# A mixture-of-experts layer on one core: router tail reordered, first expert's slots released in halves, last three experts loaded by pieces

### Which function is being tuned?

```python
# x (1, 256, 1024) f32, one layer
def moe_ffn(h, w_router, b_router, w1, b1, w2, b2):        # h = rms_norm(x, ln2), 256 tokens
    logits = h @ w_router + b_router                        # 32 experts
    top_vals, top_idx = lax.top_k(logits, 4)
    gates = softmax(top_vals)
    # each expert e gets the tokens that chose it
    ...
    hb = xb @ w1[e] + b1[e]                                 # w1[e]: 1024 x 2048 f32
    x_glu = minimum(hb[:, ::2], 7.0)
    x_lin = clip(hb[:, 1::2], -7.0, 7.0)
    act = x_glu * sigmoid(1.702 * x_glu) * (x_lin + 1.0)
    y = act @ w2[e] + b2[e]                                 # w2[e]: 1024 x 1024 f32
    ...                                                     # out[token] += gate * y

def reference(...):
    x = mixer_sublayer(x, ...)      # h @ w_in; RWKV-7, dilated and memory attention; x + mixed @ w_out
    return x + moe_ffn(rms_norm(x, ln2), ...)
```

### What does the change do?

- Router tail: VectorE finds the first half's positions after the second sum of squares instead of after quarter 6, and makes all parts of the last quarter before it ranks. TensorE gathers the first half after the last routing, into bank 2 instead of bank 5 (which `up` also writes). It turns one half of the biases before and one after `count_before(1)`. ScalarE copies two of the eight column blocks first, and the first `up` waits for these alone.
- The biases `b1` and `b2` are asked for by SyncE, between its sixth and seventh chunk, instead of by GpSimd.
- Six chunks (those that refill what the first expert has used) are loaded in two halves each, the first half after half of the slot was used. Before, only the first of them was.
- The loop runs one group less; five experts (27 to 31) are written out, and the last three (29 to 31) are loaded chunk by chunk. The last three chunks of all are loaded in halves as before.

```diff
@@ -65,11 +65,12 @@
 HI = 5
 SLOTS = HI + LO // 2 + 1
 GROUP = 3
-LOOPED = E // GROUP
+LOOPED = E // GROUP - 1
 SINGLE = 2
+HALVES = 6
 
 GROUP_LOADS = ((0, 2), (2, 2), (4, 1), (5, 1), (6, 2), (8, 2), (10, 1), (11, 1), (12, 2), (14, 2), (16, 1), (17, 1))
-TAIL_LOADS = ((0, 2), (2, 2), (4, 1), (5, 1), (6, 2), (8, 1), (9, 1), (10, 1), (11, 1))
+TAIL_LOADS = ((0, 2), (2, 2), (4, 1), (5, 1), (6, 2), (8, 2), (10, 1), (11, 1)) + tuple((t, 1) for t in range(12, 30))
 
 
 def load_of(loads, t):
@@ -1311,7 +1312,7 @@
     slot_root = small[:, 134:135]
     R = E * (NJ - 1)
     H_BANK, Y_BANK, PLACE_BANK = (4, 5), 6, 7
-    TURN_BANK, GATHER_BANK, ROOT_BANK = (7, 4), 5, 6
+    TURN_BANK, GATHER_BANK, ROOT_BANK, FIRST_BANK = (7, 4), 5, 6, 2
 
     def further_blocks(engine):
 
@@ -1334,6 +1335,14 @@
             t = HI + s
             wait_used(NMIX - LO + 2 * s + 1)
             sp.dma_start(slots[t], expert_chunk(a, t // CHUNKS, t % CHUNKS)).then_inc(arrived[t], 16)
+            if s:
+                continue
+            sp.wait_ge(sem("mixed"), 2 * NT)
+            sp.wait_ge(sem("mix_done"), 2 * NT)
+            for h in range(2):
+                sp.dma_start(g.b1raw[h][0:E, :], a["b1"][0][:, 1024 * h:1024 * h + 1024]) \
+                    .then_inc(sem("biases_in"), 16)
+            sp.dma_start(g.b2raw[0:E, :], a["b2"][0]).then_inc(sem("biases_in"), 16)
         sp.wait_ge(sem("quarter_routed"), 8)
         sp.wait_ge(sem("squares_set"), 2)
         sp.wait_ge(sem("splits_done"), 1)
@@ -1360,8 +1369,9 @@
                 sp.dma_start(slots[t % SLOTS], expert_chunk(a, expert(t // CHUNKS), t % CHUNKS)) \
                     .then_inc(arrived[t % SLOTS], 16)
 
-        two_loads(sp, SLOTS, SLOTS // CHUNKS, SLOTS % CHUNKS, (("first_half_used", 1), ("w_used", 1)))
-        load_group(0, lambda m: m, SLOTS + 1)
+        for t in range(SLOTS, SLOTS + HALVES):
+            two_loads(sp, t, t // CHUNKS, t % CHUNKS, (("first_half_used", t - SLOTS + 1), ("w_used", t - SLOTS + 1)))
+        load_group(0, lambda m: m, SLOTS + HALVES)
         load_group(GROUP, lambda m: GROUP + m, 0)
 
         def load_list(loads, used, expert):
@@ -1422,11 +1432,6 @@
             first = PIECES[m][1]
             pool.wait_ge(sem("piece_out"), m + 1)
             ptt(g.hT[:, first], g.hT[:, first], g.kT[:, m % 4], ALU.add).then_inc(sem("piece_mixed"), 1)
-        pool.wait_ge(sem("mixed"), 2 * NT)
-        pool.wait_ge(sem("mix_done"), 2 * NT)
-        for h in range(2):
-            pool.dma_start(g.b1raw[h][0:E, :], a["b1"][0][:, 1024 * h:1024 * h + 1024]).then_inc(sem("biases_in"), 16)
-        pool.dma_start(g.b2raw[0:E, :], a["b2"][0]).then_inc(sem("biases_in"), 16)
 
     def moe_vector(dve):
         own = Own(dve, sem("dve_moe_steps"))
@@ -1500,14 +1505,13 @@
                 squares_sum(0)
             if n == 5:
                 rank(0)
-            if n == 6:
-                positions(0)
         own.link(steps[0]())
         squares_sum(1)
+        positions(0)
         own.link(steps[1]())
-        rank(1)
         own.link(steps[2]())
         steps[3]().then_inc(sem("splits_done"), 1)
+        rank(1)
         dve.wait_ge(sem("splits_done"), 1)
         positions(1)
 
@@ -1661,6 +1665,12 @@
         def tokens_out(n):
 
             act.wait_ge(sem("gathered"), n)
+            if isinstance(n, int) and n == 1:
+                nc.scalar.activation(g.x_cols[:, 0:2], cut(bank(FIRST_BANK), k=KD)[:, 0:2], ACT.Copy) \
+                    .then_inc(sem("first_columns_set"), 1)
+                nc.scalar.activation(g.x_cols[:, 2:KD], cut(bank(FIRST_BANK), k=KD)[:, 2:KD], ACT.Copy) \
+                    .then_inc(sem("x_set"), 1)
+                return
             nc.scalar.activation(g.x_cols, cut(bank(GATHER_BANK), k=KD), ACT.Copy).then_inc(sem("x_set"), 1)
 
         act.wait_ge(sem("top_set"), 2)
@@ -1749,7 +1759,7 @@
             pe.wait_ge(sem("sel_set" if i else "first_sel_set"), 1)
             for k in range(KD):
                 for n, src in enumerate(g.xn_parts):
-                    ins = mm(bank(GATHER_BANK)[:, k * CAP:(k + 1) * CAP], src[:, i, k * P:(k + 1) * P],
+                    ins = mm(bank(FIRST_BANK)[:, k * CAP:(k + 1) * CAP], src[:, i, k * P:(k + 1) * P],
                              g.sel[:, i, :], start=(k == 0 and n == 0 and i == 0), stop=(n == 2 and i == 1),
                              skip_group_check=True)
             if i:
@@ -1763,18 +1773,24 @@
                 route_quarter(n - 2)
             if n >= 1:
                 turn_quarter(n - 1)
-        gather_first(0)
+        def turn_biases(h):
+
+            for n in range(8):
+                t, two, gr = n // 4, n // 2 % 2, n % 2
+                at = 4 * gr + 2 * t + two
+                ins = tr(bank(0)[:, (8 * h + n) * E:(8 * h + n + 1) * E], g.b1raw[h][0:E, at:at + 8 * P - 7:8],
+                         ident[0:E, 0:E])
+            return ins
+
         turn_quarter(7)
         route_quarter(6)
         route_quarter(7)
+        gather_first(0)
         pe.wait_ge(sem("x2_set"), 8)
         pe.wait_ge(sem("biases_in"), 48)
-        for n in range(16):
-            h, t, two, gr = n // 8, n // 4 % 2, n // 2 % 2, n % 2
-            at = 4 * gr + 2 * t + two
-            ins = tr(bank(0)[:, n * E:(n + 1) * E], g.b1raw[h][0:E, at:at + 8 * P - 7:8], ident[0:E, 0:E])
-        ins.then_inc(sem("b1_turned"), 1)
+        turn_biases(0)
         count_before(1)
+        turn_biases(1).then_inc(sem("b1_turned"), 1)
 
         def gather():
 
@@ -1827,11 +1843,11 @@
                                  w[:, k % 2, h, gr], start=(k == 0), stop=(k == KD - 1))
                     if k == KD - 1 and h == 0:
                         ins.then_inc(sem("h_done"), 1)
-                if k == 0 and isinstance(b, int) and b == 0:
+                if k == 2 * c and isinstance(b, int) and b == 0:
                     ins.then_inc(sem("first_half_used"), 1)
             ins.then_inc(sem("w_used"), 1)
 
-        def down(c, s, told, loads, halved=False):
+        def down(b, c, s, told, loads, halved=False):
 
             pe.wait_ge(arrived[told], loads)
             w = cut(slots[s], k=4)
@@ -1842,6 +1858,8 @@
                 for gr in range(2):
                     ins = mm(bank(Y_BANK)[CAP * gr:CAP * gr + CAP, :], act_of, w[:, kk, 512 * gr:512 * gr + 512],
                              start=(c == W1C and kk == 0), stop=(c == CHUNKS - 1 and kk == 3))
+                if kk == 1 and isinstance(b, int) and b == 0:
+                    ins.then_inc(sem("first_half_used"), 1)
             ins.then_inc(sem("w_used"), 1)
 
         def turn(b, h):
@@ -1868,19 +1886,20 @@
             if not last:
                 following_rows(b)
             pe.wait_ge(sem("act_set"), b * 2 + 1)
-            down(W1C, *place(W1C), halved=last)
+            down(b, W1C, *place(W1C), halved=last)
             pe.wait_ge(sem("selg_set"), b + 1)
             for i in range(NT):
                 ins = tr(bank(PLACE_BANK)[:, i * P:(i + 1) * P], g.selg[:, i, :], ident)
             ins.then_inc(sem("places_turned"), 1)
             pe.wait_ge(sem("act_set"), b * 2 + 2)
-            down(W1C + 1, *place(W1C + 1), halved=last)
+            down(b, W1C + 1, *place(W1C + 1), halved=last)
 
         def first_block(place):
 
             c = rsc[0:R]
+            pe.wait_ge(sem("first_columns_set"), 1)
+            up(0, 0, *place(0))
             pe.wait_ge(sem("x_set"), 1)
-            up(0, 0, *place(0))
             pe.wait_ge(sem("root_parts_set"), 1)
             pe.wait_ge(sem("chosen_copied"), 1)
             gather_roots()
@@ -1914,7 +1933,7 @@
                 up(b, c, *place(c), halved=last and c == W1C - 1)
             second_half(b, place, last)
 
-        first_loads = [filled[s] + 2 * SINGLE + (s == 0) for s in range(SLOTS)]
+        first_loads = [filled[s] + 2 * SINGLE + (s < HALVES) for s in range(SLOTS)]
         each = [sum(first % SLOTS == s for first, _ in GROUP_LOADS) for s in range(SLOTS)]
         looped_loads = [first_loads[s] + (LOOPED - SINGLE) * each[s] for s in range(SLOTS)]
 
@@ -1923,7 +1942,7 @@
             def place(j):
                 t = m * CHUNKS + j
                 s = t % SLOTS
-                return s, s, 16 * (filled[s] + t // SLOTS + 1 + (t >= SLOTS and s == 0))
+                return s, s, 16 * (filled[s] + t // SLOTS + 1 + (t >= SLOTS and s < HALVES))
             return place
 
         def looped_place(n, m):
```

### What does the profiler show before the change?

How to read it: one execution, slowest core, us unless ns; L and a number is a source line. 1 busy time by engine, 2 the same in 40 slices (tenths; PEclk the granted TensorE clock), 3 DMA queues, 4 the chain that set the end, 5 groups by cost and what they waited for, 6 DMA issues and landing times.

```text
span 1378.7 us, 21227 instructions
## 1 busy us (share of the span) xinstructions
PE 1310.4 (95%) x9002; PEld 701.2 (51%) x9002; DVE 361.4 (26%) x872; ACT 275.6 (20%) x502; POOL 29.6 (2%) x64
## 2 busy tenths in 40 slices
PE   8999999999999999999999999999999999999997
PEld 7877878788789533333333333333333333333332
DVE  4337755422346411112111211121111111111211
ACT  2131113422121212112211221112111212111110
POOL 3001100000010000000000000000000000000000
PEclk9999999999999999999999999999999999999999
DMA  9434341112219999999999999999999999999996
GB/s 329 160 123 153 109 140 61 63 63 88 69 32 386 400 418 426 428 423 428 429 434 428 432 427 429 435 431 431 430 426 432 432 432 431 427 429 433 433 425 253
DMA packets 64802, 453.34 MB, mean 329 GB/s; under 512 B 3448, under 2 KB 42444, under 8 KB 46188
## 3 DMA queue, kind: packets, MB, share of 16 engines
q1 hardware_dynamic: 63932, 450.90, 79.3%
q0 software_dynamic: 752, 1.61, 0.4%
q10 hardware_dynamic: 64, 0.02, 0.0%
HBM read 451.46 MB, written 1.05 MB: 328 GB/s over the span
## 4 chain that ended last, share of the span: by engine, by line
PE 68%; DMA 28%; DVE 2%; ACT 2%; issue 1%; SPq 0%; DVEq 0%
DMA arena<-w 27%; PE banks L1826 21%; PE banks L1843 9%; PE banks L961 9%; PE banks L1024 6%; PE banks L959 3%; PE banks L1812 2%; PE banks L1784 2%; PE banks L1274 2%; PE banks L1111 2%; PE banks L1146 2%; PE banks L1853 1%; PE banks L1215 1%; ACT arena L1679 1%; PE banks L1149 1%
## 5 line engine op out<-in xcount | busy, mean ns | idle before, releaser
L1826 PE MATMUL banks<-shared_arena 128*64 128x512 f32 x1376 | 317.4, 609 | 13.0 <-DMA shared_arena<-w 12.2
L1591 DVE TENSOR_TENSOR arena<-banks,arena 128x512 f32<-128x512 f32 x64 | 44.0, 687 | 724.3 <-PE banks L1853 724.3
L1826 PEld LDWEIGHTS banks<-shared_arena 128*64 128x64 f32 x1376 | 96.0, 136 | 225.0 <-issue 203.7
L1843 PE MATMUL banks<-shared_arena 128*64 128x512 f32 x688 | 157.1, 598 | 16.1 <-DVE arena L1565 8.5
L1826 PE MATMUL banks<-arena,shared_arena 128*64 128x512 f32 x672 | 150.7, 595 | 7.3 <-DMA arena<-w 7.3
L1679 ACT ACTIVATE arena<-banks,arena 128x512 f32<-128x512 f32 x64 | 44.0, 687 | 457.8 <-PE banks L1826 455.5
L961 PE MATMUL banks<-arena 128*128 128x256 f32 x480 | 106.0, 382 | 1.1 <-DVE arena L486 1.1
L1826 PEld LDWEIGHTS banks<-arena,shared_arena 128*64 128x64 f32 x672 | 46.4, 137 | 108.6 <-issue 93.6
L961 PEld LDWEIGHTS banks<-arena 128*128 128x128 f32 x480 | 92.0, 192 | 15.7 <-issue 3.1
L1024 PE MATMUL banks<-arena 128*128 128x256 f32 x384 | 96.0, 389 | 0.8 <-ACT shared_arena L850 0.8
L1843 PEld LDWEIGHTS banks<-shared_arena 128*64 128x64 f32 x688 | 48.3, 136 | 92.5 <-issue 81.8
(11 more groups left out here) (329 smaller groups left out, 1101.2 us busy)
## 6 DMA issues: line engine op xcount, KB each, us to landing
shared_arena<-w SPq DMA_DIRECT2D x34, 4096.0 KB, 33.7
shared_arena<-w SPq DMA_DIRECT2D x57, 2048.0 KB, 26.2
arena<-w SPq DMA_DIRECT2D x17, 4096.0 KB, 33.9
arena<-w SPq DMA_DIRECT2D x29, 2048.0 KB, 24.9
arena<-w_in SPq DMA_DIRECT2D x30, 1024.0 KB, 5.2
shared_arena<-w SPq DMA_DIRECT2D x8, 1024.0 KB, 32.9
arena<-w_mem_kv SPq DMA_DIRECT2D x4, 1024.0 KB, 5.0
arena<-w_out SPq DMA_DIRECT2D x4, 1024.0 KB, 5.9
```

Source lines behind the costliest of these rows:

```text
L1591: tt(cut(g.hb.rearrange("p a n -> p (a n)"), k=8), cut(bank(TURN_BANK[h]), k=8), bias.unsqueeze(2).broadcast_to([P, 8, CAP]), ALU.add).the ...
L1826: ins = mm(bank(H_BANK[h])[CAP * gr:CAP * gr + CAP, :], g.x_cols[:, k, :], w[:, k % 2, h, gr], start=(k == 0), stop=(k == KD - 1))
L1843: ins = mm(bank(Y_BANK)[CAP * gr:CAP * gr + CAP, :], act_of, w[:, kk, 512 * gr:512 * gr + 512], start=(c == W1C and kk == 0), stop=(c == C ...
```

### How fast was the old version?

| | |
|---|---|
| median of 3 runs | 1383.36 us (1382.6 to 1384.62) |
| profiled execution: time, span | 1380.9 us, 1378.7 us |
| PE busy | 1310.4 us (95% of the span) |
| DVE, ACT, POOL busy | 361.4, 275.6, 29.6 us |
| DMA moved | 453.34 MB, mean 329 GB/s |
| queue of the weights (q1) | 450.90 MB, 79.3% of 16 engines' span |
| chain that ended last | PE 68%, DMA 28%, DVE 2%, ACT 2% |

### Did it help?

Change in run time: -0.26%.

The changed kernel took 1379.13 us (median of 16 runs, 1376.13 to 1381.55); the kernel before, run beside it, 1382.67 us (16 runs, 1378.42 to 1384.92). The ratio is 0.9974 with a 95% interval of 0.9964 to 0.9984: 3.5 us faster, where 5.9 us was forecast, and inside the forecast range of 1373.5 to 1380.8. So the two spans are no measure of the change, and stretches inside them are compared. In the kernel after everything from the first load of experts' weights on stands 2.75 us later on the time axis (416.09 us, 413.34 before).

A forecast was written before the change was run, and what follows sets the result against it. The weight transfers were taken to bound the kernel from about 415 us to the last landing. The terms -1.5 - 0.4 - 4.5 + 0.5 = -5.9 us took 1383.4 to 1377.5 us, range 1373.5 to 1380.8.

The forecast's parts named there:

- The stream bounds the kernel: From about 415 us to the last landing, weight transfers at 430 GB/s bound it; TensorE about 2 us per expert faster.
- Loading the last experts by pieces: Kernel's end: last expert's first chunk lands 4.9 us sooner, end 4.5 us earlier; pieces may stream slightly slower, +0.5 us.
- Six slots released in halves: Front, 460 to 480 us: wins back most of 2.2 us the stream lost waiting for freed slots, -1.5 us.
- the reordering: Router tail: subtraction (0.43 us) leaves the ranking-to-positions gap, but first-half positions and parts now precede ranking on VectorE: 0.
- the first columns: Router tail: only the first two columns, not all eight (0.61 us), are copied before the first matmuls: 0.4 us earlier.
- The biases on SyncE: Front: biases leave GpSimd's queue, follow six chunks on SyncE's and land some us before they are needed: 0.

The follow-up runs named there:

- the tail alone with nine: Kernel before with the loop shortened, last three experts loaded by pieces, and nine instead of six first experts loaded chunk by chunk: 1381.24 us, ratio 0.9984 (0.9972 to 0.9996).

### Why was the prediction right in its direction and too large in two terms?

**The cause.** The change is 3.5 us faster, and loading the last experts' weights in another way is enough for it. With the loop one group shorter and the last three experts loaded chunk by chunk, and nothing else changed, the kernel took 1379.44 us, ratio 0.9972 (0.9961 to 0.9984); the whole change took 1379.13 us, 0.9974. From the first `up` of expert 28 to the end both need 120.1 us, where the kernel before, the front's edits (router tail, biases and halved loads) alone and the halved loads alone need 121.7 to 122.7. In the last three experts TensorE no longer waits for pairs of chunks, comes to the last one 3.3 us sooner, and less is left to do when the last bytes land: its last `down` ended 7.1 us after the last landing before, 3.0 after. In this pair of traces that is 1.65 us, and the way from the first load of experts' weights to expert 28 takes 0.4 us less. The remaining 1.4 us of the 3.5 are not located: the traces are of one execution each, and the eight profiled executions ask for that first load anywhere from 410.7 to 416.3 us.

**The stream bounds the kernel: right, but TensorE feels it only from about 900 us on.** From 700 to 900 us it ran at 431 GB/s after and 430 before, with all engines filled. (The Trainium skill, "DMA: Bandwidth & Descriptors", section "Where 436 GB/s comes from", puts the ceiling of the ports at 435 GB/s; the trace agrees, with 430.) From 480 to 900 us TensorE waits for no landing, before and after, and takes some 27.5 us per expert; behind that it waits for about two landings per expert and takes 29.2. The tail gains beside the bound: the work left behind the last landing shrinks, the stream does not get faster.

**Loading the last experts by pieces, forecast at -4.5 and +0.5 us: the mechanism right, the size too large by the traces.** The forecast took the last expert's first chunk to be there 4.9 us sooner and nearly all of that to reach the end. Three things took from it. TensorE was ready for that chunk only 3.3 us sooner: on its way through experts 28, 29 and 30 it gained 0.9, 2.1 and 0.3 us, as it waited 1.06 us for the fourth chunk of expert 30. It then waited 0.57 us for the third chunk of expert 31, and the last `down` began 2.5 us sooner. And 0.97 us of issue (time in which the profile shows nothing that TensorE waits for), 0.14 before, stood between the last copy of y and the last scatter, which began 1.65 us sooner. With the front's edits alone it was 0.67 us, so this is not the pieces' doing alone. The traces point to the loading of instructions: in the six kernels where the pause is 0.20 to 1.21 us, one 16 KB load on the instruction queue (q8) ended 1.66 to 1.77 us ahead of the scatter; in the two where it is 0.14 us, such a load had ended 3.9 us ahead and the next one had come as well. No run moved that load, so this is not shown.

The stream of the pieces was about as much slower as forecast: 425 GB/s instead of 429 from 1250 to 1340 us is 0.8 us, and over the 90 us from the first `up` of expert 28 it is 426 instead of 428, 0.4 us. The stream also ran until 1364 us before, and not to 1362.5 as the forecast read it. That the head start has to be piled up over several experts shows when only the last expert's first pair is split: the stretch from expert 28 to the end then takes 121.26 us, 0.4 less than before, not 1.6. By the times alone the term could be right: with the tail alone the kernel was 2.2 to 5.4 us faster, against 4.0 forecast.

**Six slots released in halves, forecast at -1.5 us: wrong.** Alone, the halved loads took 1380.79 us beside 1380.96 us, ratio 0.9999 (0.9986 to 1.0012), and from the first load of experts' weights to expert 28 it needed 843.49 us, 843.66 before. The step that failed was to count each hole in the stream as lost time, and to put most of the hole from 460 to 480 us down to whole slots: TensorE, which frees them, ran at half clock from 456 to 464 us in that trace, and the halves alone closed 0.4 us of the holes. And what is closed is paid back where the loop asks for its first pair, which has to wait until TensorE has used two slots:

| kernel | MB moved 180 us after the first load | 196 us after it |
|---|---|---|
| before | 74.07 | 80.78 |
| the whole change | 74.70 | 80.78 |
| the front's edits alone | 74.48 | 80.78 |
| the halved loads alone | 74.24 | 80.78 |

SyncE issues nothing from 591.07 to 602.27 us in the changed kernel, and before just as long (588.08 to 599.27). The pair goes out 186.2 and 185.9 us after the first load, as TensorE sets it. TensorE waits for VectorE alone between 480 and 720 us, so a stream that is ahead does not speed it up, and only runs dry sooner in that pause. In the changed kernel it gave up 1.5 us there. Part of that belongs to half a clock's pace of TensorE from 548 to 554 us in the same trace; the two kernels with the front's edits alone and with the halves alone paid theirs back without such a spell. With three more experts loaded chunk by chunk the hole is gone, the stream is still 1.6 us ahead of that before 300 us after the first load, and the changed kernel took 1377.65 us; but it came to expert 28 only 0.2 us sooner, so what a kept lead is worth stays open. The front's edits without the tail's took 1381.19 us, 0.3 to 3.6 us below before, of which the way to expert 28 shows 0.5 us in the trace.

**The router tail, forecast at 0 for the reordering and -0.4 us for the first columns: right up to the first `up`.** From the end of the last projection to the gather of the first block's second half it took 7.19 us before (458.17 - 450.98) and 7.22 after (460.96 - 453.74); the first `up` came 9.34 and 8.99 us after that projection, 0.35 us sooner. Whether this reaches the end is not shown: the loop's first pair was not asked for sooner.

**The biases on SyncE, forecast at 0: right as to the wait.** Their last load landed at 455.5 us, and TensorE began to turn them at 457.4 without waiting for a landing. Where they pass, the stream drops, after as before (told in the last section).

**The sum.** -5.9 us was forecast and -3.5 measured. By the traces the terms that miss are the halves (1.5 us forecast, 0.2 us on the way to expert 28 when they stand alone) and the tail (its measured parts add up to 1.65 us in this pair of traces, and 2.1 us on the mean of the tail stretches of kernels with and without it, against the 4.0 forecast). These misses come to more than the 2.4 us between forecast and time, so that the time fell into the forecast range is in part luck.

### What carries over to other kernels?

Closing a hole in a saturated stream saves nothing if the lead is paid back before it reaches a consumer that waits for the stream. Here the next request for two slots at once went out when the consumer, which was not waiting, had released them, and there the lead was paid back to the last 0.01 MB. So look for the next place where the queue waits for the consumer before counting a closed hole as a gain. At the end of the stream the granularity of the loads counts, because the consumer's work behind the last landing is exposed: there load by pieces, and over enough experts for the consumer to pile up the head start (0.4 us with one pair split, 1.6 with three experts).

### What did the runs show of the hardware that was not expected?

**Spells of half clock go with most of the spread.** TensorE's granted clock fell from 2.4 to 1.2 GHz for some 3 to 10 us at a time, at places that differ between the profiled executions: at 456 to 464 us in the kernel before and, among others, from 384 to 394 us after, where it had been busy 1.87 of 2 us before it fell. In the kernel with the tail alone it fell at about 545 us, after it had been busy all of the 8 us from 536 to 544.

```profile
384.00:386.00 2.00, 1.87 (x31) 1.60 (x26) 0.00 (x0) 0.00 (x0) 0.00 (x0) 0.93 0.00 0
...
386.00:388.00 2.00, 2.00 (x37) 2.00 (x37) 0.69 (x1) 0.00 (x0) 0.00 (x0) 0.50 0.00 0
...
388.00:390.00 2.00, 2.00 (x15) 1.62 (x13) 0.85 (x2) 0.00 (x0) 0.00 (x0) 0.50 0.00 0
```

In the kernel before the stretch from one piece's eight matmuls to another (380.25 to 398.51 us) takes 18.3 us, after 21.4 (379.88 to 401.25), so the first load of experts' weights was asked for at 416.09 us instead of 413.34. Whether the front's edits bring this spell on is not settled: all three profiled kernels that have them show it, and of the five without them only the one with the last pair split (382 to 390 us). Runs sort themselves by the mean granted clock: at 0.996 the kernel before took 1380.3 us (mean of the 12 such runs beside the tail alone), the changed one 1377.3 (7), the tail alone 1377.8 (5); at 0.994, 1383.2 (15), 1380.3 (5) and 1380.7 (4). So 0.002 of mean clock go with about 3 us, and at equal clock the change is worth 2.9 to 3.1 us and its tail alone 2.5. The halved loads alone come out 0.8 and 1.0 us faster in this way, on three runs at each clock beside their own runs of before, so a small gain of theirs is not excluded.

**0.39 MB of biases cost the stream over 2 us, whichever queue asks for them.** After, on SyncE's queue:

```profile
449.00:450.00 1.00, 1.00 (x10) 0.92 (x9) 0.88 (x5) 0.00 (x0) 0.00 (x0) 1.00 1.08 275
...
451.00:452.00 1.00, 1.00 (x6) 0.90 (x5) 0.93 (x3) 0.16 (x2) 0.00 (x0) 1.00 0.94 168
...
453.00:454.00 1.00, 1.00 (x9) 0.92 (x7) 0.17 (x1) 0.00 (x0) 0.00 (x0) 1.00 0.90 238
```

Before, on GpSimd's:

```profile
426.00:427.00 1.00, 1.00 (x7) 0.85 (x6) 0.27 (x1) 0.00 (x0) 0.00 (x0) 1.00 1.00 287
...
427.00:428.00 1.00, 1.00 (x7) 0.90 (x6) 0.91 (x2) 0.73 (x3) 0.00 (x0) 1.00 0.85 238
...
428.00:429.00 1.00, 1.00 (x7) 0.87 (x6) 0.90 (x4) 0.05 (x1) 0.00 (x0) 1.00 1.07 291
```

The engines count as full in most of these windows, at 39 to 68% of the stream's 430 GB/s. Over the five microseconds from 449 us the changed kernel's stream moved 1.12 MB, where 430 GB/s would have moved 2.15: 2.4 us. Over the eight from 426 us before, 2.40 MB instead of 3.44: 2.4 us as well. Where the other kernel's biases pass, each stream is full: 422 to 429 GB/s before from 440 to 460 us, 422 to 429 after from 420 to 440 us.

**One front stretch stays unexplained.** The tail alone and the tail alone with nine needed 846.5 and 846.4 us from the first load to expert 28, the other six kernels 843.1 to 844.1. In the first a half-clock spell at 544 us held TensorE back, the loop's first pair went out 3.6 us later than before, and 300 us after the first load the stream was 3.2 us behind that of before (123.95 MB instead of 125.32). In the second there is no spell at that place, and the stream was 0.8 us behind (124.96 MB); that leaves some 1.9 of its 2.7 us open.
